# Token shift in the input projection, head norm and RWKV preparation as one stage, RWKV's norm and gate in eighths

**Profiler page.** How to read it: one execution, slowest core, us unless ns; L and a number is a source line. 1 busy time by engine, 2 the same in 40 slices (tenths; PEclk the granted TensorE clock), 3 DMA queues, 4 the chain that set the end, 5 groups by cost and what they waited for, 6 DMA issues and landing times. The chain is left out here.

```text
span 5127.3 us, 72757 instructions
## 1 busy us (share of the span) xinstructions
PE 4590.5 (90%) x31434; PEld 3426.2 (67%) x31434; DVE 2513.9 (49%) x3769; ACT 942.4 (18%) x1647; POOL 468.0 (9%) x364
## 2 busy tenths in 40 slices
PE   5998799946888959999999999988897999999997
PEld 4775466625888825777766667767776567777554
DVE  6651788875555533322215556557888342222002
ACT  2000355542222212111100021111111021111001
POOL 1210100001000000212200012200000012121000
PEclk7999799967999979999999999999998999999999
DMA  4341000031000012111124413211000211111211
GB/s 178 100 152 39 1 1 1 1 121 44 20 20 20 14 56 73 42 33 41 41 91 127 131 55 120 70 62 42 31 22 32 94 54 34 41 42 40 67 34 46
DMA packets 302953, 286.16 MB, mean 56 GB/s; under 512 B 57472, under 2 KB 258537, under 8 KB 302346
## 3 DMA queue, kind: packets, MB, share of 16 engines
q1 hardware_dynamic: 273194, 191.31, 12.5%
q0 software_dynamic: 11280, 44.04, 2.5%
q10 hardware_dynamic: 18160, 46.15, 2.4%
HBM read 222.88 MB, written 58.59 MB: 55 GB/s over the span
## 5 line engine op out<-in xcount | busy, mean ns | idle before, releaser
L544 PE MATMUL acc<-arena 128*128 128x288 f32 x7504 | 1835.9, 408 | 20.8 <-ACT arena L599 9.9
L544 PEld LDWEIGHTS acc<-arena 128*128 128x128 f32 x7504 | 1428.8, 191 | 426.1 <-issue 14.3
L671 PE MATMUL acc<-arena 128*128 128x384 f32 x2880 | 937.9, 488 | 30.6 <-DMA arena<-in_ab_w_out 19.8
L671 PEld LDWEIGHTS acc<-arena 128*128 128x128 f32 x2880 | 548.5, 191 | 412.3 <-DMA arena<-in_ab_w_out 20.4
L804 DVE TENSOR_TENSOR arena<-acc,arena 128x576 f32<-128x576 f32 x44 | 33.4, 758 | 846.8 <-PE acc L544 846.8
L731 DVE SCALAR_TENSOR_TENSOR arena<-acc,arena 128x128 f32<-128x128 f32 (+1 forms) x96 | 47.5, 515 | 636.4 <-PE acc L671 636.4
L599 ACT ACTIVATE arena<-acc 128x576 f32<-128x576 f32 x201 | 130.9, 651 | 1141.3 <-PE acc L544 1141.3
L297 DVE SCALAR_TENSOR_TENSOR arena<-arena 128x512 f32<-128x512 f32 x336 | 244.5, 769 | 14.2 <-issue 1.8
L1138 PE MATMUL acc<-arena 128*128 128x128 f32 x1296 | 203.3, 297 | 42.3 <-DVE arena L1253 39.0
L711 ACT ACTIVATE arena<-arena 128x384 f32<-128x384 f32 x96 | 50.4, 525 | 976.5 <-DVE arena L731 816.4
L1138 PEld LDWEIGHTS acc<-arena 128*128 128x128 f32 x1296 | 165.9, 197 | 88.1 <-issue 83.2
(11 more groups left out here) (311 smaller groups left out, 5405.9 us busy)
## 6 DMA issues: line engine op xcount, KB each, us to landing
arena<-in_ffn_w SPq DMA_DIRECT2D x88, 512.0 KB, 5.1
arena<-in_ada_w ACTq DMA_DIRECT2D x12, 2048.0 KB, 8.1
arena<-in_ada_w POOLq DMA_DIRECT2D x24, 1024.0 KB, 5.6
arena<-in_ffn_w SPq DMA_DIRECT2D x14, 1408.0 KB, 7.0
arena<-scratch_x_d ACTq DMA_DIRECT2D x32, 576.0 KB, 9.0
scratch_z_d<-arena SPq DMA_DIRECT2D x28, 576.0 KB, 2.8
arena<-scratch_z_d SPq DMA_DIRECT2D x28, 576.0 KB, 5.6
scratch_x_d<-arena POOLq DMA_DIRECT2D x24, 576.0 KB, 4.2
```

Source lines behind the costliest of these rows:

```text
L544: last = pe.matmul(self.k.bank(bank + h, QC), left[:, q, :], right[:, q, h * QC:(h + 1) * QC], start=(q == 0 and p not in self.ON_TOP), st ...
L671: last = pe.matmul(k.bank(3 * (m % 2) + tc, TC), weight(m, kt), src(kt)[:, cols(tc)], start=(kt == 0), stop=(kt == n_k - 1))
```

**Timings so far.**

- median of 3 runs: 5131.23 us (5130.67 to 5131.35)
- profiled execution: 5129.09 us
- its span: 5127.3 us
- mean granted TensorE clock: 0.946
- TensorE busy: 4590.5 us, 90% of the span
- VectorE busy: 2513.9 us, 49%
- ScalarE busy: 942.4 us, 18%
- GpSimd busy: 468.0 us, 9%

**Task.**

```python
def _head_rms(o, g):                       # attention heads, width 64
    return o * rsqrt(mean(o * o) + 1e-5) * g

def _center_shift(p, mu):                  # the token shift
    return p + mu[0] * (prev - p) + mu[1] * (nxt - p)

def _rwkv_mix(rw, lp, s0f, s0b):
    rw = _center_shift(rw, lp['mu'])       # 1792 columns: r, k, v, decay and icl inputs, gate input
    g = sigmoid(gd) @ lp['g_up']
    kk = k * lp['k_k'];  kk = kk / max(sqrt(sum(kk * kk)), 1e-12)     # per head
    for d in (forward, backward):
        decay, a = ...                     # from tanh(wd) @ w_up[d], ad @ a_up[d]
        kd = k * (1 + (a - 1) * lp['k_a'])
        yd, sd = _rwkv_scan(r, decay, kd, v, kk, kk * a, s0)
        out[d] = yd + sum(r * kd * lp['r_k']) * v                     # the bonus
    y = out[0] + out[1]
    y = (y - mean(y)) * rsqrt(var(y) + GN_EPS)
    return (y * lp['ln_g'] + lp['ln_b']) * g
```

**Modification.**

1. The token shift moves from `stage_rwkv_pre` into `stage_project`. ScalarE scales a finished RWKV tile into a second pair of tiles, `mixed`, VectorE adds the two shifted terms, and `mixed` goes to memory.
2. `stage_head_norm` is gone. `stage_rwkv_pre` now holds the head norm too, loads the 14 tiles in place without a ring, and forms both norms on 32 partitions; the factors of the head norm are spread and applied in eight units among the LORA turns. The sum of the sigmoids goes to VectorE, r times k is made early, the bonus works in place in four tiles, and the nine V turns stand between the bonus products.
3. In `stage_rwkv`, `products_1` to `products_3` stand together between levels 0 and 1 and the exponentials at the head of ScalarE's turn; `ar` and `end` have three buffers in place of two.
4. `stage_rwkv_post` forms root and reciprocal once, on [32 x 288], and normalises and gates in eight units of 576 tokens.
5. `stage_rwkv_post` also issues the load of the output projection's first slab.

The core of the diff:

```diff
 stage_project
+            def store(p):
+                for m in (2 * p, 2 * p + 1):
+                    sp.wait_ge(shifted, m + 1)
+                    sp.dma_start(rw_d[m], mixed[:, m % 2, :]).then_inc(stored, 16)
...
+                if i >= 4:
+                    for j in range(2):
+                        m = 2 * (i - 4) + j
+                        act.wait_ge(g.out[21 if j else 12], i + 1)
...
+                        act.activation(mixed[:, j, :], ring[:, j, :], ACT.Copy, scale=c0[:, m:m + 1]).then_inc(kept, 1)
                 if 1 <= i < n_ada:
                     c = (ADA_FIRST + i) * 512
                     act.wait_ge(ada_weighed, i)
...
+            def shift(m):
+                v, raw = mixed[:, m % 2, :], ring[:, m % 2, :]
+                dve.wait_ge(kept, m + 1)
+                for a, n in GROUPS:
+                    dve.scalar_tensor_tensor(out=v[:, a + 1:a + n], in0=raw[:, a:a + n - 1], scalar=mu[:, m:m + 1],
+                                             in1=v[:, a + 1:a + n], op0=ALU.mult, op1=ALU.add)
+                dve.drain()
...
+                if i >= 4:
+                    dve.wait_ge(g.out[11], i + 1)
+                    for j in range(2):
+                        shift(2 * (i - 4) + j)
                 if i < n_ada:
                     dve.wait_ge(ada_in, 16 * (i + 1))

 stage_rwkv_pre, tensor
+            sums(kk, 6, hn_sq, hn_sum)
+            sums(ya, 7, kk_sq, kk_sum)
             pe.wait_ge(wu_in, 64)
             pe.wait_ge(gated, 1)
-            for n in range(4):
+            for n in range(8):
                 loras(n)
...
+                spread(root_h, n, 6, hn_wide)
             pe.wait_ge(kk_inv, 1)
...
+                spread(root_k, n, 2 * (n % 4), kk_wide)
...
+                for q in ((0, 1), (2, 3), (4, 5), (6, 7, 8))[t]:
+                    turn(q)

 stage_rwkv_pre, vector
             for n, (p, d) in enumerate(LORAS):
-                shift(6 + n)
+                dve.wait_ge(hn_wide, n + 1)
+                dve.scalar_tensor_tensor(out=pair(oa, n), in0=pair(oa, n), scalar=gain, in1=wide(6), op0=ALU.mult, op1=ALU.mult).then_inc(hn_done, 1)
                 dve.wait_ge(sig, n + 1)
...
+                if d == 1:
+                    dve.tensor_tensor(ya[:, p, :], sa[:, (2 * p) % 4, :], sa[:, (2 * p + 1) % 4, :], ALU.add).then_inc(ks_set, 1)

 stage_rwkv, vector
                     level(j, 0, 0)
                     level(j, 0, 1)
+                    if ahead:
+                        products_1(j + 1)
+                        dve.wait_ge(pe_prep.sem, pe_prep.at(j, "bkt_1"))
+                        products_2(j + 1)
+                        products_3(j + 1)
                     level(j, 1, 0)

 stage_rwkv_post, tensor
+            means(0)
+            means(1)
+            pe.wait_ge(sel_in, 32)
+            sums(0)
+            means(2)
...
+            sums(3).then_inc(var, 1)
+            gate(0)
+            gate(1)
+            spread(0)
+            spread(1)
+            for n in range(2, 8):
+                spread(n)
+                gate(n)

 stage_rwkv_post, sync
+            sp.dma_start(k.tiles(H0, KT, 128), A["ab_w_out"][0].rearrange("(k p) n -> p k n", p=128)[:, :, 0:128]).then_inc(mix_in, 16)
```

More of the change, by code:

```diff
@@ new lines, in stage_rwkv_pre @@
+    lora, sig, scanned, mask_set = S("lora"), S("sigmoids"), S("scanned"), S("mask_set")
+    sa_out, el_out = [S(f"sa_out{j}") for j in range(4)], [S(f"el_out{j}") for j in range(2)]
+    kr_set, ks_set, af_set, bon_set, bon_sum, ya_set = (S(f"bonus_{n}") for n in ("kr", "ks", "af", "set", "sum", "out"))
+    vt_ready, vt_copied = S("vt"), S("vt_copied")
+    wide = lambda b: k.psum[:, 512 * b:512 * b + 1024].rearrange("p (g n) -> p g n", g=2)[:, :, 0:TG]
+    pair = lambda v, n: v[:, n // 2, (n % 2) * 2 * TG:(n % 2 + 1) * 2 * TG].rearrange("p (g n) -> p g n", g=2)
@@ L1583, in _ @@
                 last.then_inc(ya_set, 1)
+            for p in range(4):
+                dve.wait_ge(af_set, p + 1)
+                dve.wait_ge(kr_set, p + 1)
+                dve.tensor_tensor(ya[:, p, :], ya[:, p, :], kr[p], ALU.mult).then_inc(bon_set, 1)
+                if p:
+                    bonus(p - 1)
+            bonus(3)
 CHUNKS = T // C
@@ L1604, in stage_rwkv @@
     st = u64(k.at(FREE_V + 4096, 512))
-    ar = [k.tiles(FREE_Z + 1024 * j, U, 2 * C) for j in range(2)]
+    ar = [k.tiles(at, U, 2 * C) for at in (FREE_Z, FREE_Z + 1024, FREE_V + 4608)]
     bk = k.tiles(FREE_Z + 2048, U, 2 * C)
@@ L1930, in stage_rwkv_post @@
-    eps_set, scaled = S("eps"), S("scaled")
-    with nc.Block() as block:
+    gup_in, sel_in, eps_set = S("gup_in"), S("sel_in"), S("eps")
+    mean, centred, squared, var, rooted, inv = (S(n) for n in ("mean", "centred", "squared", "var", "root", "inverse"))
+    wide_set, normed, scaled, gate_set, done = (S(n) for n in ("wide", "normed", "scaled", "gate", "done"))
+    wide = lambda b: k.psum[:, 512 * b:512 * b + 1024].rearrange("p (g n) -> p g n", g=2)[:, :, 0:TG]
+    cols = lambda n: slice((n % 2) * 2 * TG, (n % 2 + 1) * 2 * TG)
@@ L1954, in _, with spread @@
-                last.then_inc(gate_ready, 1)
+                for g in range(4):
+                    s = 8 * g + 2 * t
+                    last = pe.matmul(k.bank(6, TG)[0:32, :], selb[:, 32 - s:64 - s], sq[:, t, g * TG:(g + 1) * TG],
+                                     start=(t == 0 and g == 0), stop=(t == 3 and g == 3))
+                return last
+            def spread(n):
+                if n == 0:
+                    pe.wait_ge(inv, 1)
+                if n >= 2:
+                    pe.wait_ge(normed, n - 1)
+                for g in range(2):
+                    last = pe.matmul(k.bank(2 * (n % 2) + g, TG), selt[0:32, 4 * (n // 2) + 2 * (n % 2) + g, :], root, start=True, stop=True)
+                last.then_inc(wide_set, 1)
@@ new lines, in gate @@
+            def gate(n):
+                if n == 0:
+                    pe.wait_ge(centred, 4)
+                    pe.wait_ge(gup_in, 16)
+                if n == 1:
+                    pe.wait_ge(rooted, 1)
+                if n >= 2:
+                    pe.wait_ge(done, n - 1)
+                for g in range(2):
+                    c = (2 * (n % 2) + g) * TG
+                    last = pe.matmul(k.bank(4 + 2 * (n % 2) + g, TG), gup[:, (n // 2) * 128:(n // 2 + 1) * 128], rs[:, 13, c:c + TG], start=True, stop=True)
+                last.then_inc(gate_set, 1)
@@ L1969, in _, with gated @@
+            act.wait_ge(eps_set, 1)
+            act.wait_ge(var, 1)
+            act.activation(root, k.bank(6, TG)[0:32, :], ACT.Sqrt, bias=eps[0:32, :], scale=1.0 / C).then_inc(rooted, 1)
+            for n in range(8):
+                act.wait_ge(normed, n + 1)
+                v = ya[:, n // 2, cols(n)]
+                act.activation(v, v, ACT.Identity, scale=k.col("ln_g", n // 2), bias=k.col("ln_b", n // 2)).then_inc(scaled, 1)
         @block.vector
         def _(dve):
+            def gated(n):
+                dve.wait_ge(scaled, n + 1)
+                dve.wait_ge(gate_set, n + 1)
+                dve.tensor_tensor(pair(out, n), wide(4 + 2 * (n % 2)), pair(ya, n), ALU.mult).then_inc(done, 1)
@@ L1987, in _, with stage_mixer_out @@
-                last.then_inc(done, 1)
-def stage_mixer_out(k, A, scratch, x_stored):
+            dve.wait_ge(rooted, 1)
+            dve.reciprocal(root, root).then_inc(inv, 1)
+            for n in range(8):
+                dve.wait_ge(wide_set, n + 1)
+                dve.tensor_tensor(pair(ya, n), wide(2 * (n % 2)), pair(ya, n), ALU.mult).then_inc(normed, 1)
+                if n:
+                    gated(n - 1)
+            gated(7)
+def stage_mixer_out(k, A, scratch, x_stored, mix_in):
```

414 lines of the change are left out of this document (161 added, 253 removed).

**Effect.** The edit saved 2.8% of the run time.

The changed kernel takes 4986.34 us (median of 4 runs, 4984.75 to 4986.92) against 5131.29 us of the kernel before in the same comparison: a ratio of 0.9716 with a 95% interval of 0.9699 to 0.9733, so 145 us less. The prediction was 4973 with a range of 4945 to 5006. The profiled execution took 4986.92 us, its span is 4985.1 us at a mean granted clock of 0.953.

A forecast was written before the change was run, and what follows sets the result against it. Loop bound by TensorE, norms and preparation by chains of engines; 7 - 72 - 37 - 47 - 9 = -158 us gives 4971 profiled, 4973 as a median; own range 4960 to 4988, wider range 4945 to 5006.

The forecast's parts named there:

- What bounds the stages: Loop bound by TensorE, with gaps ahead of level 5 and the gram products; norms and preparation are chains of engines.
- Shift in the projection: Projection: two shifts per pair on VectorE, hidden except ahead of the last store; +7 us, bounds 5 and 9.
- I cost it at nothing: Projection: weighing delayed by the later slab load still ends before TensorE needs its result; 0 us, otherwise 6.4 per pair.
- the first of the prediction's own signs of being wrong: Projection: TensorE waits for L945's successor within the pairs, meaning the shift is in the way.
- the short price: Projection: a VectorE shift pass costs 1.54 us, clear of GpSimd's sums; at the long price a pair's shifts take 14.
- Merged stage: Head norm and preparation as one stage: 188.9 us become 117 with a barrier; -72, own range -60 to -92.
- The first rival: Full clock in the merged stage: LORA turns at 5 us, spreads at half their time; 20 us less, 4953; chance 0.15.
- Loop: RWKV loop: moved products end most of two TensorE waits, 2.4 us per turn over 16 turns; -37, bounds 25 and 42.
- room of about 1.3 us: Loop, between levels 0 and 1: 5.00 us of products fit VectorE's 6.52 us wait with about 1.3 us left after drains.
- Norm and gate: RWKV's norm in eighths with one reciprocal: 39 us at full clock, 60 at half; -47, bounds -23 and -50.
- The half-clock rival: Half clock in RWKV's norm too: 60 us instead of 39, 8 more in the merged tail; 5002; chance 0.12.
- First slab: Output projection: its first product no longer waits for its slab, now loaded behind the norm; -9, bounds -8 and -9.2.

**Why the prediction was right, and where it was off.**

*What bounds the stages* held: the loop was won by closing two named gaps, which the run with the old order shows; that the other stages were won by shorter chains is read from the traces.

*Shift in the projection*, +7: the first block ended 6.3 us later, as the two shifts and the store behind the last combination said, and the run with the tail moved shows that the tail was nearly all of it. That the sum was hit so closely is in part luck: with the same projection the v products started 5 to 14 us later than before, by trace. "I cost it at nothing" was the weak step. The slab's landing was taken over at 7.9 us from loads issued at another moment; the loads behind shifts took 12.1 to 12.7. The weighing then ends after VectorE is wanted, and TensorE waits 0.5 us for it in the trace after (the first of the prediction's own signs of being wrong), and 2.9 us with a fall of the clock in two other runs, where the block ended 7 and 8 us later still. The passes themselves ran at the short price, 1.54 us each, clear of GpSimd's sums, as was assumed.

*Merged stage*, -72, measured -68.7: the order of the chain and most of its lengths were right (its written terms add up to 114.7, not 115.6). The LORA turns were put at 6.5 us because the row before showed that; the head norm's spreads inside them, 2.28 us of TensorE at half clock in a turn, were not counted, and the turns came out at 6.94. The first rival, full clock, had its cause named wrongly (shifts and GpSimd gone); most of what the stage needs for it is spreads of 128 rows, with which five of seven steps are 5.24 us.

*Loop*, -37, measured -40.4: 2.4 us a turn, as counted, in 13 of 16; the other three, 31.3 to 32.2 us before, came down to 28.2 to 28.6 as well and gave the 3 us over. The room of about 1.3 us was 1.49.

*Norm and gate*, -47, measured -33.8: the mis-sized term. The failed step is "Dense work on 128 rows stands right before and between the spreads, as it does in the loop at 0.98, so I take 39." The loop's products have 64 rows, not 128, and 128-row work beside the spreads did not hold the clock. The half-clock rival said 60; the stage runs its first half at full clock and the spreads and gates at half, 52. The rows that should have decided were those used for the merged stage: 15.72 us of back-to-back spreads without a rise. The rule they were weighed against, in the Trainium skill's page "TensorE: Matmul & The Clock Gate", section "Part 1: The HAM clock gate", that sustained activity releases the throttle, fails here once more: TensorE, without a pause from 1716.23, stayed at half clock from 1720.4 to 1744.8, and ran the same instructions on 128 rows at full.

*First slab*, -9, measured -8.2. The unchanged stages behind it took 2.7 us more in this trace, and 3104.7 to 3107.5 us in the other traces of changed kernels, where the one trace of before has 3103.8; what of that is the change stays open.

**What to carry to other kernels.**

A matrix product that contracts over few partitions is cheap in instructions but can cost the clock of its neighbours; where such products come in numbers, padding them to 128 rows with zeros may be worth more than it costs (13 us in one stage here, 17 in the other), and the granted clock of the stage tells. Work that is moved beside a long stage is free only as long as every load behind it still lands in time, so the landing is to be read at the new issue time or the load issued ahead of the new work; and its tail at the end of a block belongs in the next one.

**What was not expected of the hardware.**

The clock depends on the rows of a product, not only on whether TensorE is busy: in the norm stage TensorE was busy without a pause from 1716 to 1745, the last 24 us at half clock, with 32-row spreads between 128-row gates, and with zero rows added to the spreads the clock was 1.00. A pause of 0.75 us ahead of them did not matter. In the merged stage the same zeros gave 0.89 instead of 0.69, and what still pulls it down there is open. A load of 2 MB landed in 7.7 to 7.9 us when it was issued 8 us ahead of 1 MB of other loads, and in 12.1 to 12.7 when it was issued 1.8 to 2.6 us behind them.
